# Turning the scanned gate rows back to columns: transposes into 64 columns, or one-hot matmuls into 32

### Which function is being tuned?

```python
# one direction of the mLSTM; ig: input gate, lf: log-sigmoid of the forget gate
b = jnp.cumsum(lfc, axis=-1)
a = jnp.where(mask, b[..., :, None] - b[..., None, :] + igc[..., None, :], -jnp.inf)
g = b + m[..., None]
m_t = jnp.maximum(g, jnp.max(a, -1))
h = num / jnp.maximum(jnp.abs(den), jnp.exp(-m_t))[..., None]
# one direction of the SSD
cs = jnp.cumsum(dtc * A, axis=1)
Lm = jnp.exp(jnp.where(mask, cs[:, :, None] - cs[:, None, :], -jnp.inf))
```

### What does the change do?

The rows are turned back by true matmuls against four columns of the identity, which pick the four rows that are wanted, 32 of them instead of 24 transposes of all 8 or 16 rows. `m` is now summed by VectorE as rows, ahead of the turn, rather than as columns behind it, and the matmuls write the columns in the order of `cols`. Behind the turn VectorE has one copy and one negation instead of two copies, two negations and two sums.

```diff
@@ first_projection_stage
-        sums, c_, mx = ([scratch(2 + 2 * i + d)[0:16 if i == 0 else 8] for d in range(2)] for i in range(3))
-        rows_back = ps[:, 5, 0:T * 64].rearrange("p (t c) -> p t c", t=T)
+        sums, c_, mx, m = ([scratch(2 + 2 * i + d)[0:16 if i == 0 else 8] for d in range(2)] for i in range(4))
@@ TensorE
                 for t in range(T):
-                    for src, rows, first in ((c_, 8, 0), (mx, 8, 16), (sums, 16, 32)):
+                    for q, (src, rows, first) in enumerate(((c_, 8, 0), (mx, 8, 0), (m, 8, 0), (sums, 16, 8))):
                         for d in range(2):
-                            last = nc.tensor.transpose(rows_back[:, t, first + d * rows:first + (d + 1) * rows],
-                                                       src[d][:, t * P:(t + 1) * P], ident[0:rows, 0:rows])
+                            o = q * 8 + d * 4
+                            last = nc.tensor.matmul(ps[:, 5, t * 32 + o:t * 32 + o + 4],
+                                                    src[d][:, t * P:(t + 1) * P],
+                                                    ident[0:rows, first + d * 4:first + d * 4 + 4],
+                                                    start=True, stop=True)
@@ VectorE
-                    last = v.tensor_tensor_scan(mx[d][:, w], c_[d][:, w], c_[d][:, w], -3e38, ALU.max, ALU.bypass)
+                    link(v.tensor_tensor_scan(mx[d][:, w], c_[d][:, w], c_[d][:, w], -3e38, ALU.max, ALU.bypass))
+                    last = v.tensor_tensor(m[d][:, :], mx[d][:, :], sums[d][0:8, :], ALU.add)
                 last.then_inc(scanned, 1)
@@
                 dve.wait_ge(turned_back, 1)
-                for d in range(2):
-                    by_kind = rows_back[:, :, 0:32].rearrange("p t (q r) -> p t q r", q=2)[:, :, :, 12 * d:12 * d + 4]
-                    total = rows_back[:, :, 32 + 20 * d:36 + 20 * d]
-                    decay = rows_back[:, :, 40 + 20 * d:44 + 20 * d]
-                    v.tensor_copy(cols[:, :, 0:16].rearrange("p t (q r) -> p t q r", q=2)[:, :, :, 4 * d:4 * d + 4], by_kind)
-                    link(v.tensor_scalar(cols[:, :, 24 + 4 * d:28 + 4 * d], decay, -1.0, None, ALU.mult))
-                    v.tensor_tensor(cols[:, :, 16 + 4 * d:20 + 4 * d], cols[:, :, 8 + 4 * d:12 + 4 * d], total, ALU.add)
+                src = ps[:, 5, 0:T * 32].rearrange("p (t c) -> p t c", t=T)
+                v.tensor_copy(cols[:, :, 0:24], src[:, :, 0:24])
+                v.tensor_scalar(cols[:, :, 24:32], src[:, :, 24:32], -1.0, None, ALU.mult)
```

### What does the profiler show before the change?

One profiled execution on the slowest core, in us unless ns is written; L12 is line 12 of the kernel. 1 busy time (PEld: TensorE's weight loads), 2 busy tenths in 40 slices (PEclk: granted clock), 3 DMA queues, 4 the chain that ended last, 5 costly groups with the idle time before them and its releaser, 6 DMA issues. The chain is left out here.

```text
span 2859.6 us, 33561 instructions
## 1 busy us (share of the span) xinstructions
PE 2512.6 (88%) x12648; PEld 2058.2 (72%) x12648; DVE 1487.6 (52%) x2514; ACT 1214.6 (42%) x2420; POOL 655.8 (23%) x348
## 2 busy tenths in 40 slices
PE   6989787957989787965998889999979989899998
PEld 6867676747867676745686768888876857788886
DVE  1755657852755657853598633222225985333222
ACT  3446626743446626743554623222136546222211
POOL 3401405754401405752350100000023501000000
PEclk9999888988989888986998999999979989999999
DMA  4110018952110018952220022222211201123221
GB/s 146 57 49 1 1 60 340 353 220 94 57 49 1 1 60 332 358 212 78 74 89 16 17 84 89 103 89 94 72 59 60 104 1 62 50 88 104 88 85 63
DMA packets 53792, 282.97 MB, mean 99 GB/s; under 512 B 13056, under 2 KB 13056, under 8 KB 27008
## 3 DMA queue, kind: packets, MB, share of 16 engines
q1 hardware_dynamic: 44416, 264.03, 25.7%
q0 software_dynamic: 9216, 16.80, 1.5%
HBM read 274.49 MB, written 23.07 MB: 104 GB/s over the span
## 5 line engine op out<-in xcount | busy, mean ns | idle before, releaser
L185 ACT ACTIVATE weights_hi<-weights_raw 128x2048 fp32r<-128x2048 f32 (+5 forms) x138 | 240.8, 1745 | 665.3 <-PE ps L208 619.6
L195 POOL TENSOR_TENSOR weights_lo<-weights_raw,weights_hi 128x2048 fp32r<-128x2048 f32 (+5 forms) x60 | 263.3, 4388 | 848.8 <-ACT weights_hi L185 807.0
L195 DVE TENSOR_TENSOR weights_lo<-weights_raw,weights_hi 128x2048 fp32r<-128x2048 f32 (+3 forms) x78 | 165.5, 2122 | 534.5 <-ACT weights_hi L185 534.5
L206 PE MATMUL ps<-y2t_hi,weights_hi 128*128 128x512 f32 x704 | 279.5, 397 | 10.2 <-PEq L1606 10.2
L207 PE MATMUL ps<-y2t_lo,weights_hi 128*128 128x512 f32 x704 | 282.4, 401 | 0.0
L208 PE MATMUL ps<-y2t_hi,weights_lo 128*128 128x512 f32 x704 | 277.4, 394 | 0.0
L206 PE MATMUL ps<-weights_hi,attn_ht_hi 128*128 128x512 f32 (+2 forms) x576 | 215.8, 375 | 4.7 <-PEq L229 4.7
L208 PE MATMUL ps<-weights_hi,attn_ht_lo 128*128 128x512 f32 (+2 forms) x576 | 213.3, 370 | 0.0
L207 PE MATMUL ps<-weights_lo,attn_ht_hi 128*128 128x512 f32 (+2 forms) x576 | 213.0, 370 | 0.0
L206 PEld LDWEIGHTS ps<-y2t_hi,weights_hi 128*128 128x128 f32 x704 | 133.2, 189 | 45.7 <-DVE weights_lo L195 10.9
L208 PEld LDWEIGHTS ps<-y2t_hi,weights_lo 128*128 128x128 f32 x704 | 133.2, 189 | 31.6
(11 more groups left out here) (459 smaller groups left out, 5828.4 us busy)
## 6 DMA issues: line engine op xcount, KB each, us to landing
weights_raw<-in_stream SPq DMA_DIRECT2D x108, 1024.0 KB, 4.8
weights_raw<-in_expert_gu SPq DMA_DIRECT2D x34, 1024.0 KB, 9.4
expert_raw<-in_expert_gu SPq DMA_DIRECT2D x30, 1024.0 KB, 9.4
expert_raw<-in_expert_down SPq DMA_DIRECT2D x18, 1024.0 KB, 8.1
weights_raw<-in_expert_down SPq DMA_DIRECT2D x14, 1024.0 KB, 8.1
weights_raw<-in_stream SPq DMA_DIRECT2D x12, 960.0 KB, 4.6
ln_more<-expert_rows SPq DMA_DIRECT2D x16, 512.0 KB, 7.2
weights_raw<-in_stream SPq DMA_DIRECT2D x8, 700.0 KB, 12.5
```

The lines of the kernel that those rows point to most:

```text
L185: self.nc.scalar.activation(self.split_tiles(u)[0][:, 0:n], self.env.raw[:, u % self.RAW, 0:n], ACT.Copy).then_inc(self.hi_ready, 1)
L195: eng.tensor_tensor(lo[:, 0:n], self.env.raw[:, u % self.RAW, 0:n], hi[:, 0:n].bitcast(F32), ALU.subtract).then_inc(self.lo_ready, 1)
L206: nc.tensor.matmul(out, a[0], b[0], start=start, stop=False, **more)
```

### What were the times without the change?

| | |
|---|---|
| median of 3 runs | 2864.25 us (2861.34 to 2876.51) |
| profiled execution | 2861.34 us, span 2859.6 us |
| TensorE (PE) busy | 2512.6 us, 88% of the span |
| VectorE (DVE) busy | 1487.6 us, 52% |
| ScalarE (ACT) busy | 1214.6 us, 42% |
| GpSimd (POOL) busy | 655.8 us, 23% |
| mean granted TensorE clock | 0.926 |

### What was expected?

The end of the projection stage was taken as bound by TensorE, its tail in the path; 2.9 us for matmuls less 0.55 us for VectorE, twice, gave 4.6 us on 2864.25 us, put at 2868.5 us, range 2860.5 to 2876.5 us.

### What happened to the run time?

Slower: a run takes 0.54% more time than it did.

| | before | after |
|---|---|---|
| median | 2863.92 us (14 runs) | 2881.89 us (2876.07 to 2897.14, 14 runs) |
| ratio to before | | 1.0054, interval 1.0039 to 1.0068 |
| span of the profiled execution | 2859.6 us | 2877.3 us |
| TensorE busy, matmuls | 2512.6 us, x12648 | 2532.5 us, x12728 |
| mean granted TensorE clock | 0.926 | 0.924 |

The change made the kernel slower by about half a per cent, right at the half-per-cent bound (the interval reaches to both sides of it), and outside the range that was given. The ratio is estimated from the single runs; the two medians alone differ by 18.0 us, 0.63%. TensorE's busy time grew by 19.9 us and the span by 17.7 us: the loss is on TensorE, in the path.

The account below looks back on a forecast made before the run.

Parts of the forecast that it names:

- half-per-cent bound: Whole kernel: a time within 0.5% counts as no change; chances 0.93 within, 0.02 faster and 0.05 slower by over 0.5%.
- Where the change acts, and that its tail is on the path: End of the projection stage, once a layer: last products, 24 transposes (1.66 us), six VectorE operations, then the next stage.
- That VectorE's added sums are hidden: Ahead of the tail: two added sums, some 1.5 us a layer with waits, fit in VectorE's 8.09 us idle time.
- That VectorE's tail loses 0.55 us: Behind the turn, each layer: six VectorE operations of 0.87 us become two independent ones, about 0.3 us.
- That 32 true matmuls take 4.3 to 4.8 us: The turn, each layer: 135 to 150 ns per matmul instead of 1.66 us for 24 transposes, 2.7 to 3.1 us more.
- The strongest way to a slower end: The turn: matmuls don't overlap, each 275 ns behind a 192 ns load; 15 us, 13 more a layer, 2890 us.
- the sum: Both layers: 2.9 - 0.55 = 2.3 us slower each, 4.6 us in all, taken from 2864.25 to 2868.5 us.

### Why was the prediction wrong?

The prediction was 2868.5 us, 0.16% slower, with a range of 2860.5 to 2876.5 us. Measured were 2881.89 us, 1.0054 times before (1.0039 to 1.0068). The main cause: the 32 one-hot matmuls of a layer are 64 records on TensorE, two for each, 114 ns apart at the full clock, and the clock falls to half while they run, where they are 213 ns apart; so the turn takes 11.26 and 11.57 us in the two layers instead of 1.66 us, on the path.

- **Where the change acts, and that its tail is on the path: right.** The turn (the instructions that bring the scanned rows back to columns), VectorE's last operations and the next stage stand one behind the other. The next stage begins 9.1 and 9.4 us later in the two layers, counted from the turn's start; that is 18.5 us, and the span grew by 17.7 us.
- **That VectorE's added sums are hidden: right.** With the sums made as rows and everything turned by 32 transposes, the kernel took 0.9982 times before (0.9956 to 1.0007), and the turn 2.16 us.
- **That VectorE's tail loses 0.55 us: right.** From the turn's end to the next stage it was 1.21 us before (149.28 to 150.49) and is 0.69 us now (159.44 to 160.13).
- **That 32 true matmuls take 4.3 to 4.8 us: wrong; this is the step that failed.** It was taken as 32 times 135 to 150 ns. They took 11.26 and 11.57 us. Two things were missed, the second put at nothing without a reason.
  - *The count.* The pace of 150 ns was read from 22 records of small true matmuls and put down as 22 matmuls. Each true fp32 matmul is two records. The profile before could have told: line 1091 issues 128 matmuls in the two layers (16 units of 4 tiles each) and the trace has 256 records of them, while 48 transposes show as 48. With 64 records at 114 ns, the pace of 32 such records at the full clock, the turn would be 7.3 us: 5.6 us more than before a layer, 5.1 after VectorE's gain, 10 us in all, 2874 us. That pace holds: with the turn in two blocks between large products, its 64 records took 7.5 us in the first layer, nearly all at the full clock.
  - *The clock.* The other 4.0 and 4.3 us of the turns are the clock's, 8 us of the 18.5. It was full for the first 2.8 and 2.5 us and at half for the rest, and 94 records took 20 us at that level (213 ns each) when the turn was issued twice. That the clock falls near the turn is not new: in the kernel before it fell 2.8 and 2.2 us after the turn's start, just behind the transposes, and with 32 transposes in one layer of two, 0.1 us behind them. New is that the turn is still running then, and that the clock stayed at half as long as it ran: 13.7 us in each layer, against 3.4 and 6.8 us before. With all other work as before and the 24 transposes made true matmuls, the turn was 8.59 and 8.28 us and the clock fell within it as well. In all six traces of kernels with true matmuls it fell in both layers, 2 to 5 us after the first of them, so this is not chance.
- **The strongest way to a slower end named the right instructions, not the right mechanism.** It was a turn of 15 us, in which each matmul takes a whole duration behind its load, at 2890 us. The turn was 11.3 us, and by another way: records that overlap, but twice as many, and half the clock.
- **A slip in the sum.** 4.6 us on 2864.25 us are 2868.9 us, not 2868.5; it decides nothing.

It isn't enough to move these matmuls. Put in two blocks of 16 between the last large products, they made 1.0045 times before (1.0016 to 1.0075), no clear gain over the change: in the first layer the clock fell about 1 us behind the first block, and the products behind it ran 0.40 us apart instead of 0.22. With the matmuls spread in fours over the last 24 products, the stretch from the last transposes ahead of those products to the next stage took 26.9 us in the first layer, where the change took 20.3 us (18.4 us in another trace of it) and the kernel before 11.2 us.

Two rules of the Trainium skill bear on this. The Trainium skill's "FP8 and Floating Point Precision", section "TensorE Precision Notes", gives true FP32 four passes through the array. The trace agrees that there is more than one, but shows two records for each, and it is the records that pace small matmuls: 114 ns. The Trainium skill's "TensorE: Matmul & The Clock Gate", section "LDWEIGHTS (loading the stationary operand)", says that a load takes its time by the columns that it loads, not by the rows; by its formula an estimate for 128 columns is 107 ns. The loads of 8 rows took 187 ns at the full clock here, and those of 128 rows 192 ns, so the rows made nearly no difference, as it says. The durations are longer than its figure, and the paces lie on both sides of it: 114 ns a record for the true matmuls, 65 to 70 ns for the transposes, which load 128 columns too. Here the measurement decides.

Picking four rows by four columns made no record shorter: at the half clock the true matmuls with 8 and 16 columns ran 24 records in 5 us, 208 ns each, and those with four columns 213 ns each.

Of the 18.5 us by which the next stages begin later, about 10 are the records at the full clock, less VectorE's gain, and about 8 the clock. Behind the turn little changes: in the next stages the half clock lasts 4.5 and 3.9 us after the change and lasted 3.3 and 6.1 us before, 1.0 us less in all.

What stays open: which property of the true matmuls goes with the clock that stays at half (few columns, few rows, or the two records) wasn't separated. The kernel with 24 true matmuls has an interval that reaches 1, and rests on its trace. Whether a form of the same matmuls with one record each would keep the clock up wasn't tried.

### What carries over to other kernels?

Before a transpose is made a one-hot fp32 matmul to save columns or a later operation, count the records of true fp32 matmuls against the instructions of the program (x256 for 128 here) and take the pace of a record, because fewer columns didn't make it cheaper here. Then look at the granted clock in the stretch: with small true matmuls, alone or mixed with large ones, it was at half here within 2 to 5 us, and what still runs then pays, as does the work behind. The VectorE operations that were saved were worth 0.5 us a layer; the turn cost 9.6 us more.

### What was unexpected on the hardware?

- TensorE's clock fell though TensorE was busy without a gap. It fell 2 to 5 us after the first small fp32 matmul of a turn, in every kernel that had them, and it stayed at half for more than 20 us on end where they went on that long, even when nearly half of that time went to 480-column products.
- The same rows were turned by transposes 65 to 70 ns apart (32 in 2.16 us), at a full clock. It fell 0.1 to 1.1 us behind the last of them in three of four turns, and not at all in the fourth.
- One of VectorE's scans over 512 columns took 2.75 us in both layers of the kernel after, where its twin takes 1.21 us. Both times it began while GpSimd's subtraction of 128 by 768 ran (138.79 to 140.93 us in the first layer). It cost nothing, since VectorE stood idle for 14.96 us ahead of its last operations; its cause wasn't tested.
